# Modulation weights of a hybrid diffusion layer multiplied in f32 as landed, instead of as split bf16 halves

**Profiler page.** How to read it: one execution, slowest core, us unless ns; L and a number is a source line. 1 busy time by engine, 2 the same in 40 slices (tenths; PEclk the granted TensorE clock), 3 DMA queues, 4 the chain that set the end, 5 groups by cost and what they waited for, 6 DMA issues and landing times.

```text
span 1848.9 us, 39348 instructions
## 1 busy us (share of the span) xinstructions
PE 1454.0 (79%) x16889; PEld 1075.1 (58%) x16890; DVE 1114.4 (60%) x1357; ACT 996.2 (54%) x1093; POOL 10.0 (1%) x20
## 2 busy tenths in 40 slices
PE   3576888989999768999998665768879966666764
PEld 1334655544444258999998333446658835666663
DVE  3634665532426375888885256347645657999983
ACT  3744654313323545888784137456435555888871
POOL 1000000000000000000000000000000000000000
PEclk9788799979999978999998766878889986988886
DMA  8321324301323012999993323224533523999980
GB/s 314 120 91 46 138 92 158 138 0 59 123 91 137 0 52 75 363 344 353 348 350 121 138 99 120 92 91 160 193 128 137 183 91 102 394 395 394 394 320 24
DMA packets 148564, 322.27 MB, mean 174 GB/s; under 512 B 4762, under 2 KB 16510, under 8 KB 148464
## 3 DMA queue, kind: packets, MB, share of 16 engines
q1 hardware_dynamic: 147296, 317.20, 47.8%
q0 software_dynamic: 1168, 3.61, 0.6%
HBM read 319.75 MB, written 1.05 MB: 174 GB/s over the span
## 4 chain that ended last, share of the span: by engine, by line
PE 56%; DVE 17%; ACT 11%; DMA 10%; issue 4%; DVEq 1%; SPq 0%; ACTq 0%
PE banks L466 55%; DVE wlo L1450 9%; DMA stage<-in_moe_w_up 9%; ACT whi L1034 5%; ACT arena L1034 4%; DVE arena L1450 4%; DVE arena L1458 1%; ACT L1034 1%; DMA stage<-in_w_mod 1%; ACT h L1034 1%; PE banks L1005 1%; PE banks L634 1%; DVE xT L1458 0%; DVEq L2010 0%; DVEq L2009 0%
## 5 line engine op out<-in xcount | busy, mean ns | idle before, releaser
L1450 DVE TENSOR_TENSOR wlo<-stage,whi 128x2048 bf16<-128x2048 f32 (+2 forms) x276 | 673.8, 2469 | 264.8 <-ACT whi L1034 264.5
L466 PE MATMUL banks<-arena,whi 128*128 128x144 bf16 (+3 forms) x6656 | 587.8, 226 | 113.8 <-DVE wlo L1450 89.7
L1034 ACT ACTIVATE whi<-stage 128x2048 bf16<-128x2048 f32 (+2 forms) x276 | 557.7, 2047 | 48.4 <-DMA stage<-in_moe_w_gate 19.0
L466 PEld LDWEIGHTS banks<-arena,whi 128*128 128x128 bf16 x6656 | 466.2, 103 | 154.1 <-issue 86.4
L466 PE MATMUL banks<-arena,wlo 128*128 128x144 bf16 (+3 forms) x3328 | 547.7, 226 | 1.1 <-issue 1.1
L1034 ACT ACTIVATE arena<-banks 128x512 f32<-128x512 f32 (+4 forms) x355 | 180.9, 534 | 500.8 <-PE banks L466 421.5
L466 PE MATMUL banks<-arena 128*128 128x128 bf16 (+8 forms) x1544 | 269.6, 337 | 95.5 <-DVE arena L1450 34.0
L466 PEld LDWEIGHTS banks<-arena,wlo 128*128 128x128 bf16 x3328 | 330.9, 103 | 19.7 <-issue 3.2
L466 PE MATMUL banks<-h,whi 128*128 128x512 bf16 (+1 forms) x1248 | 298.7, 333 | 35.8 <-DVE h L1450 34.1
L466 PEld LDWEIGHTS banks<-arena 128*128 128x128 bf16 (+4 forms) x1544 | 172.4, 155 | 170.9 <-issue 66.9
L466 PE MATMUL banks<-h,wlo 128*128 128x512 bf16 (+1 forms) x624 | 207.7, 333 | 0.0
(11 more groups left out here) (144 smaller groups left out, 821.8 us busy)
## 6 DMA issues: line engine op xcount, KB each, us to landing
stage<-in_moe_w_gate SPq DMA_DIRECT2D x64, 1024.0 KB, 8.7
stage<-in_moe_w_up SPq DMA_DIRECT2D x64, 1024.0 KB, 7.8
stage<-in_moe_w_down SPq DMA_DIRECT2D x64, 1024.0 KB, 7.8
stage<-in_w_mod SPq DMA_DIRECT2D x24, 2048.0 KB, 9.1
stage<-in_w_in SPq DMA_DIRECT2D x14, 2048.0 KB, 7.9
stage<-in_w_out SPq DMA_DIRECT2D x4, 2048.0 KB, 7.8
stage<-in_w_in SPq DMA_DIRECT2D x6, 1024.0 KB, 6.2
stage<-in_w_pa SPq DMA_DIRECT2D x4, 1024.0 KB, 5.0
```

The source lines that it names most:

```text
L466: return nc.tensor.matmul(o, a, b, start=start, stop=stop)
L1034: return nc.scalar.activation(o, i, func, **kw)
L1450: return nc.vector.tensor_tensor(o, a, b, op)
```

**Timings so far.**

- median of 3 runs: 1850.41 us (1850.29 to 1854.4)
- profiled execution: 1850.74 us, span 1848.9 us
- TensorE matmul busy: 1454.0 us (79%)
- TensorE weight load busy: 1075.1 us (58%)
- VectorE busy: 1114.4 us (60%)
- ScalarE busy: 996.2 us (54%)
- mean granted TensorE clock: 0.876
- chain that ended last: TensorE 56%, VectorE 17%, ScalarE 11%, DMA 10%, issue 4%

**Task.**

```python
silu_c, silu_cc = silu(c), silu(c_ctx)[None]
for l in range(DEPTH):                       # DEPTH = 2
    mod   = split(silu_c  @ w_mod[l] + b_mod[l], 6)     # w_mod[l] is 1024 x 6144, f32
    mod_c = split(silu_cc @ w_mod[l] + b_mod[l], 6)     # the last layer needs only the first two
    h = rms_norm(x, norm1_g[l]) * (1 + mod[1]) + mod[0]
    y = merge(attention(h), hyena(h), gmlp(h))          # hyena's filters come from a small sine network
    x = x + mod[2] * y
    x = x + mod[5] * moe_ffn(rms_norm(x, norm2_g[l]) * (1 + mod[4]) + mod[3])   # 16 experts, top 2
    # the same for the context stream (in the last layer only its keys and values)
```

**Modification.** The bf16 halves of the modulation units are gone, on ScalarE, on VectorE and for `c` itself. TensorE waits for the unit's DMA and multiplies the f32 stage buffer by the f32 `cT`, one matmul for each weight tile instead of three. The stage buffer is refilled when TensorE has used it. Waits that kept the modulation halves and the mixers' halves apart in `whi` and `wlo` go too. Unit 4 now stands ahead of the key projection, and in layer 1 units 5 to 11 stand one tile later within their head.

```diff
-        chl = sb("chl", [P, KD, 2, 2], BF16)
...
                         if k0 == "mod":
-                            sp.wait_ge(s_mod_lo, l * NMOD + i0 + 1)
+                            sp.wait_ge(s_mod, l * NMOD + i0 + 1)
...
             def modulation(l, g, m):
 
+                where_at = SEQ.index(("mod", g))
                 if m == 0:
-                    pe.wait_ge(s_mod_lo, l * NMOD + g + 1)
+                    pe.wait_ge(*landed(l, where_at))
                     if g == 0 and l == 0:
-                        pe.wait_ge(*after("c_split"))
+                        pe.wait_ge(*after("silu_c"))
                 at = g * 8 + m * 2
                 o = ps[1][:, at:at + 2] if g < 4 else ps[7][:, 352 + at:354 + at]
+                w = stage[:, where_at % RING, :]
                 for k in range(KD):
-                    last = mm3(o, weights(mod_slot(g), k, 512, m * P, m * P + P), (chl[:, k, 0, :], chl[:, k, 1, :]),
-                               k == 0, k == KD - 1)
+                    last = mm(o, w[:, k * 512 + m * P:k * 512 + m * P + P], cT[:, k, :], k == 0, k == KD - 1)
...
+                pe.wait_ge(*after("kr_copied", l))
+                modulate(4)
                 pe.wait_ge(*after("kvn_ready", l))
...
                 query(0)
                 query(1)
-                modulate(4)
                 head_turn(1, 0)
...
-                    if t % ntile == 0 and t // ntile < HEADS - 1:
+                    if t % ntile == l and t // ntile < HEADS - 1:
                         modulate(5 + t // ntile)
...
             def split_hi(l, i, su, n_landed, width, slot):
 
                 act.wait_ge(*n_landed)
-                if i < 3:
-
-                    act.wait_ge(s_mod, l * NMOD + 4)
-                elif i == 4:
-                    act.wait_ge(s_mod, (l + 1) * NMOD)
...
-            def mod_hi(l, g, part=None):
...
-                for half in (0, 1) if part is None else (part,):
-                    f(whi[:, mod_slot(g), half_at(half)], stage[:, SEQ.index(("mod", g)) % RING, half_at(half)],
-                      ACT.Copy).then_inc(s_mod_hi, 1)
...
-            def mod_lo(l, g, part=None):
-
-                slot = mod_slot(g)
-                for half in (0, 1) if part is None else (part,):
-                    dve.wait_ge(s_mod_hi, 2 * (l * NMOD + g) + half + 1)
-                    last = tt(wlo[:, slot, half_at(half)], stage[:, SEQ.index(("mod", g)) % RING, half_at(half)],
-                              whi[:, slot, half_at(half)], ALU.subtract)
-                    if half == 1:
-                        last.then_inc(s_mod_lo, 1)
```

More of the change, by code:

```diff
@@ L249, in build @@
         s_hi, s_lo, s_used = sem_of("hi_split"), sem_of("lo_split"), sem_of("unit_used")
-        s_mod, s_mod_hi, s_mod_lo = sem_of("mod_unit_used"), sem_of("mod_hi_split"), sem_of("mod_lo_split")
-        def mod_slot(g):
-            return g % RING if g < 4 else 1 + g % 2
+        s_mod = sem_of("mod_unit_used")
         def dma_unit(l, i):
@@ L1063, in rsqrt @@
                     f(o, o, ACT.Exp, scale=-0.5).then_inc(*done)
-            def mod_hi(l, g, part=None):
[L1067 to L1074, removed]
-                for half in (0, 1) if part is None else (part,):
-                    f(whi[:, mod_slot(g), half_at(half)], stage[:, SEQ.index(("mod", g)) % RING, half_at(half)],
-                      ACT.Copy).then_inc(s_mod_hi, 1)
             act.wait_ge(*after("small_loaded", 3))
             f(cT[:], cT[:], ACT.Silu).then_inc(*now("silu_c"))
-            act.wait_ge(*after("silu_c"))
-            f(chl[:, :, 0, :], cT[:], ACT.Copy).then_inc(*now("c_hi"))
             for l in range(DEPTH):
@@ L1089, in _ @@
                     f(fh[0:HID, i, :], fr_[0:HID, :], ACT.Sin).then_inc(*now("filter_act", l, "sin", i))
-                    mod_hi(l, i)
                 for c in range(2):
@@ L1096, in _ @@
                     f(ksq[:, c, :], kf[:, c, :], ACT.Square).then_inc(*now("filter_act", l, "sq", c))
-                mod_hi(l, 2)
                 act.wait_ge(*after("filter_pe", l, "ssq"))
@@ L1100, in _ @@
                 rsqrt([(krs[:, :], ps[0][:, 0:256], 1.0, slice(None), now("filter_act", l, "rsqrt"))])
-                mod_hi(l, 3)
                 def squares(which):
@@ L1163, in _ @@
                        (rq[:, 1, :], ps[1][:, :], 1.0 / KVR, slice(None), now("kv_low_rsqrt", l))])
-                mod_hi(l, 4)
                 nq, ntile = n // P, (4 if l == 0 else 2)
@@ L1228, in prob_turned @@
                       ps[3 + t % 3][:, 0:nk * P].rearrange("p (c q) -> p c q", c=nk), ACT.Copy).then_inc(*now("prob_turned", l, t))
-                mod_hi(l, 5)
                 exps(0)
@@ L1235, in _ @@
                     i, part = t // ntile, t % ntile
-                    if part < 2 and i < HEADS - 2:
-                        mod_hi(l, 6 + i, part)
-                    elif part == 0 and i == HEADS - 2:
+                    if part == 0 and i == HEADS - 2:
                         split(l, 4)
@@ L1484, in _ @@
             nc.vector.memset(small[:, 61:62], 0.0).then_inc(*now("eps_set"))
-            dve.wait_ge(*after("c_hi"))
-            tt(chl[:, :, 1, :], cT[:], chl[:, :, 0, :], ALU.subtract).then_inc(*now("c_split"))
             for l in range(DEPTH):
@@ L1504, in _ @@
                     ts(fr_[w, :], fa[w, :], 3.1415925, -3.1415925, ALU.min, ALU.max).then_inc(*now("filter_dve", l, "arg", i))
-                    if i == 0:
-                        mod_lo(l, 0)
                 link(nc.vector.memset(fh[HID:HID + 1, 1, :], 1.0))
                 stt(dec[0:1, :], dec[0:1, :], -1.0, dec[0:1, :], ALU.mult, ALU.max).then_inc(*now("filter_dve", l, "decay_abs"))
-                mod_lo(l, 1)
                 for c in range(2):
@@ L1512, in _ @@
                     tt(kf[:, c, :], ps[2 + c][:, :], decay[:, c, :], ALU.mult).then_inc(*now("filter_dve", l, "k", c))
-                mod_lo(l, 2)
                 dve.wait_ge(*after("filter_act", l, "rsqrt"))
@@ L1526, in _ @@
                 last.then_inc(*now("filter_dve", l, "ab"))
-                mod_lo(l, 3)
                 for fch in range(2):
@@ L1660, in _ @@
                 query_ready(1)
-                mod_lo(l, 4)
                 key_ready(2)
@@ L1681, in head_out @@
                     tt(aT[:, j, 1, c], bank[:, 0:LX], aT[:, j, 0, c], ALU.subtract).then_inc(*now("a_done", l, j, g))
-                mod_lo(l, 5)
                 maxes(0)
@@ L1695, in _ @@
                         head_out(p // ng // 2, p % ng)
-                    if part < 2 and i < HEADS - 2:
-                        mod_lo(l, 6 + i, part)
-                    elif part == 0 and i == HEADS - 2:
+                    if part == 0 and i == HEADS - 2:
                         split(l, 4)
```

**Estimate beforehand.** No one engine binds where the change acts: ScalarE and VectorE share the openings' filter chain with splits, TensorE is nearly full in attention. Openings 10 + unit 4 14 + attention 11 = 35 us off 1850.4, near 1815 us, range 1788 to 1846.

**Outcome.** Change in run time: +6.1%.

The changed kernel takes 1964.66 us (median, 1960.38 to 1967.18) against 1852.41 us for the kernel before in the same runs: a ratio of 1.0606, 95% interval 1.0585 to 1.0627. The forecast was 1815 us.

The account below looks back on a forecast made before the run.

Parts of the forecast that it names:

- the price of an f32 matmul: Attention's units: 30.5 / 159 = 0.19 us of TensorE at most for each f32 matmul, so 3.6 to 6.1 us a unit.
- 21 + 13 us of idle: Attention, layers 0 and 1: TensorE busy 86 of 107 and 65 of 78 us, so at most this idle can go.
- The lower bound: Attention's units: an f32 matmul with 2 moving columns takes at least 0.11 us, four bf16 loads of 28 ns.
- the clocks of before: Attention: granted clocks of 0.84 in layer 0 and 0.77 in layer 1.
- The openings: Opening of each layer: the filter no longer waits behind unit 0's split, the f32 unit is longer; 5 us net off each.
- Unit 4: Its last half, 2.72 us of matmuls and the gap before them leave the chain; about 7 us a layer, 14 in all.
- Attention: Some 28 us of idle go and 17 us come back as matmul time; 11 us net off, mostly in layer 0.
- The experts: Experts: untouched by the change, they keep their time.
- The other side: f32 weight load can't be hidden, 8 us a unit; attention loses, opening gains nothing; near 1860 us. Chance of slower 0.06.

**Why the prediction was wrong.**

**The main cause.** Each modulation unit, 32 weight tiles of 128 x 128, takes 11.0 us of TensorE in f32 (265.1 us for 24) against 2.6 to 2.7 us as three bf16 products. The two parts of the change were measured apart. With the changed waits and order, no splits, and three bf16 matmuls on the top halves of the weights for each f32 one (the low part left out), the kernel took 1777.8 us. The same with f32 matmuls is the change itself, 1964.7 us. So leaving out the splits and moving the units is worth 73 us off the 1850.7 us that the kernel before took in the same runs, and the f32 matmuls cost 187 us on top. With the splits and order of before and only the matmuls in f32 it was 2076.3 us, 226 more than before.

By stage, from the chains of the three profiles (us; attention is counted from its first scores, in layer 0 to the turn of its last tile of probabilities, in layer 1 to the end of the projections behind it, which are some 31 us in all three kernels; the opening of layer 1 is counted from the landing of its last table):

| stage | before | changed | same without f32 matmuls |
|---|---|---|---|
| layer 0: opening | 94.0 | 119.4 | 84.7 |
| layer 0: projections, keys, heads | 90.7 | 80.8 | 80.8 |
| layer 0: attention | 119.7 | 159.1 | 96.4 |
| layer 1: opening | 75.1 | 97.3 | 68.1 |
| layer 1: projections, keys, heads | 73.4 | 65.9 | 65.1 |
| layer 1: attention and the projections behind | 122.9 | 167.4 | 109.4 |
| all the rest, experts included | 1273 | 1273 | 1271 |

**The step that failed: the price of an f32 matmul.** The prediction divided 30.5 us of TensorE by 159 f32 "matmuls" of attention, got 0.19 us, and took that as the most that one could cost, so 3.6 to 6.1 us a unit. The 159 were records, not matmuls: an f32 matmul leaves two. The kernel shows it: attention of layer 0 turns 96 tiles of probabilities, 128 x 128 each, with one matmul a tile, and its row in the trace of the kernel before, up to 330 us, has 192 records:

```profile
L466 PE MATMUL banks<-arena 128*128 128x128 f32 x192 | 35.7, 335 | 15.8 <-DVE arena L1454 15.6
```

So the same division gives 0.38 us a matmul and 32 x 0.38 = 12.3 us a unit; measured were 11.0 us. At 12.3 us the fourteen units in attention alone add 14 x (12.3 - 2.7) = 134 us of TensorE, against the 21 + 13 us of idle that the prediction counted there, and the sign was plain before the run. Its own range was stretched too: 6 to 24 us a layer of added matmul time is 12 to 48 us in all, and it took 17 of them without a reason.

**The lower bound had no base.** The lower bound of 0.11 us for an f32 matmul came from four bf16 loads of 28 ns. In the trace one f32 record, of the two, takes 110 ns at 2.4 GHz and 213 ns at 1.2 GHz, while bf16 loads with 128 columns follow each other every 25 to 28 ns at both levels. The time depends on the weight columns: with two matmuls of 64 columns for each of 128 a unit fell to 8.8 us and the kernel, in one run, to 1923.4 us. The Trainium skill says that a true FP32 product makes four passes through the array ("FP8 and Floating Point Precision", section "TensorE Precision Notes"), and that fast weight load is on for 128 weight columns only if the type is not FP32 ("TensorE: Matmul & The Clock Gate", section "Weight-path perf modes — Fast Weight Load (FWL) and DoubleRow"). This case's trace agrees with the second rule in that the f32 loads take 110 and 213 ns, about four and eight times the 25 to 28 ns of the bf16 ones of the same width; of the passes it shows only the two records.

**The clock made it dearer.** The prediction priced the units at the clocks of before. f32 units that lie wholly on the lower level took 13.65 to 13.81 us, and the others 8.5 to 11.6; attention's granted clock was 0.73 and 0.75 with them, 0.84 and 0.81 before, 0.88 and 0.87 with bf16 units in the same arrangement. The other matmuls of those windows were slower as well: without the units they took 157.5 - 73.8 = 83.7 us in layer 0 with f32 units around them and 94.8 - 18.0 = 76.7 us with bf16 units, and in layer 1 4.1 us more (81.5 against 77.3). That fits the lower clock; no run shows it apart from other causes.

**The openings.** 5 us off each was forecast, with the longer f32 unit in front of the filter matmuls already counted. They grew by 25.4 and 22.2 us: the units took 49.8 us of TensorE in layer 0's opening and 47.5 us in layer 1's, and the chain is there one solid piece of TensorE of 74 and 72 us, filter matmuls included. With bf16 matmuls in the same arrangement the openings were 9.3 and 7.0 us shorter than before, so the splits were worth more than forecast.

**Unit 4: right in size.** About 7 us a layer were to leave the chain between the opening and attention, because unit 4 moves to idle time of TensorE; 9.9 and 7.5 us did. In layer 0 its 11.6 us lie under steps of ScalarE and VectorE in the chain, as forecast. In layer 1 its 9.4 us stand in the chain, inside an unbroken piece of TensorE of 47.0 us; the same steps with a bf16 unit took 47.4 us, so it cost nothing there either.

**Attention.** 28 us of idle were to go and 17 us to come back. The idle did go: without the f32 cost attention became 23.3 and 13.5 us shorter, 37 in all. That is all of the idle that there was: 37 us when attention is followed to its last matmuls at 307.8 and 1322.4 us (the prediction had stopped at 292 and 1310 us and counted 34). What came back was not 17 but 62.7 and 58.0 us, against the same arrangement with bf16 matmuls. So a net gain of 11 us became a loss of 39 and 45.

**The experts: right.** All the rest took 1273 us in both kernels.

**The other side.** The strongest way to a slower kernel was named, an f32 weight load that can't be hidden, but with 8 us a unit and an end near 1860 us. The mechanism was that one, but its price was too low twice: the unit took 11.0 us, and the kernel with 64 weight columns a matmul, whose unit took 8.8 us, ended at 1923.4 us and not near 1860.

**What to carry to other kernels.**

Before pricing an instruction from a group's row, check its count against the loops of the program: an f32 matmul stands there as two records, so busy time over count is half its price. Where the moving operand is narrow, the weight load is the price: three bf16 products with 128 columns cost 3 x 25 to 3 x 28 = 75 to 84 ns here, and one f32 product 220 to 430 ns by the clock. Taking splits off ScalarE and VectorE is worth something (73 us here) only as long as TensorE, nearly full in the same stage, does not pay for it.

**What the runs showed of the hardware that was not expected.**

- bf16 weight loads with 128 columns and two moving columns hardly changed with the granted clock: a unit of 96 took 2.70 us at 0.50 and 2.55 us at 1.00. f32 loads went from 213 to 110 ns. The switch to f32 made work that hardly minded the lower clock into work that does.
- In the first three units of the changed kernel (24 to 77 us) the records stand about 213 ns apart although the profile shows a granted clock of 1.00 there. The second of them, below beside the first unit of layer 1, ran with next to no DMA traffic, so traffic is not what slowed it. That TensorE was at its lower level there is inferred from the pace alone; the clock shown at the start of an execution is to be doubted, and the pace of f32 records says more.

```profile
45.70:59.60 13.90, 13.81 (x64) 13.73 (x64) 0.00 (x0) 1.00 0.00 1
1141.80:1155.60 13.80, 13.80 (x64) 13.71 (x64) 0.00 (x0) 0.50 0.00 0
```

- Two f32 matmuls with 64 weight columns are cheaper than one with 128: 8.8 us a unit against 11.0, and 41 us over the kernel (one run). Why is left open.
